# Differential attention's second product with the probabilities as weights, and its epilogue token-major

### What is the reference?

```python
s = jnp.einsum('bqhcd,bkhcd->bhcqk', qi, k).astype(jnp.float32) * sm_scale
...
bias = jnp.where(dist >= 0, -slopes[:, None, None] * dist.astype(jnp.float32), -jnp.inf)
p = jax.nn.softmax(s + bias[None, :, None], axis=-1)             # (b, H, 2, Q, L)
a = p[:, :, 0] - lam * p[:, :, 1]
return jnp.einsum('bhqk,bkhd->bqhd', a.astype(v.dtype), v)
...
o = rms_norm(o, subln_w) * (1.0 - lam_init)
```

### What does the change do?

V is stored token-major with 64 channels per head and a 65th column of ones. In the second product a block of 128 keys by 128 queries of the probabilities is the weight, and the 65 columns of V move; each matmul of up to 512 columns becomes up to four of 65, into one PSUM region per 128 queries. The result has the queries on the partitions. After a head, the divisor's reciprocal is taken (8 per partition), one component's is multiplied by minus lambda, both are multiplied in, and GpSimd adds the two components. After two heads GpSimd squares, VectorE sums, GpSimd takes the power -1/2 and scales; four transposes bring the pair back to channel-major, and ScalarE writes it out with the norm's weight as scale. One more buffer for probabilities is there (`ptx`).

```diff
+    def recip(self, out, in_):
+        self.op('dve', lambda e: e.reciprocal(out, real(in_)), [in_], [out], 0.165 + width(in_) / 960.0)
...
-    vb = sb("v", [128, NT, 2, 3, 64], BF16)
+    vb = sb("v", [128, NT, 4, 66], BF16)
+    ptx = sb("pt", [128, 2, 512], BF16)
...
-        PT = [aq.alloc([2, 512], BF16)]
+        PT = [ptx, aq.alloc([2, 512], BF16)]
...
             for c in range(2):
-                P.mm(acc[:, c, c0:c1], vaug(kb, hd), pt[:, c, c0:c1], start=fst, stop=fin)
+                for qb in range(c0 // 128, c1 // 128):
+                    P.mm(acc[:, c, qb * 65:qb * 65 + 65], pt[:, c, qb * 128:qb * 128 + 128], vb[:, kb, hd, 0:65],
+                         start=fst and qb == 0, stop=fin and qb == 3)
...
-            P.copy('dve', oV[rv], acc[rv])
-            P.act(lnS[rv], acc[rsum_], AF.Ln)
+            k = hd % 2
+            av = acc[:, :, 0:260].rearrange("p c (q e) -> p c q e", e=65)
+            r = rsm[:, k, 0:8].rearrange("p (c q) -> p c q", c=2)
+            P.recip(r, av[:, :, :, 64])
+            P.ts('dve', r[:, 1, :], r[:, 1, :], neglam, None, op0=ALU.mult)
+            P.tt('dve', oV[k], av[:, :, :, 0:64], r.unsqueeze(3).to_broadcast([128, 2, 4, 64]), ALU.mult)
+            P.tt('pool', oo[:, :, k, :], oV[k][:, 0], oV[k][:, 1], ALU.add)
 
         def att_pair_end(s, pr):
-            P.act(lnS, lnS, AF.Exp, scale=-1.0)
-            P.tt('dve', oV, oV, lnS, ALU.mult)
-            P.stt(oo, oV[:, 1, :], neglam, oV[:, 0, :], ALU.mult, ALU.add)
+            fl = lambda ap: ap.rearrange("p q k d -> p (q k) d")
+            ss = ssb[:, pr, :]
             P.tt('pool', osq, oo, oo, ALU.mult)
+            P.rsum(ss, fl(osq))
+            P.ts('dve', ss, ss, 1.0 / 64, EPS, op0=ALU.mult, op1=ALU.add)
+            P.tt('pool', ss, ss, neghalf.to_broadcast([128, 8]), ALU.pow)
+            P.tt('pool', fl(ob), fl(oo), ss.unsqueeze(2).to_broadcast([128, 8, 64]), ALU.mult)
             b = P.tile(m2)
-            P.mm(b, bd64b, osq)
-            P.act(ors, b, AF.Ln, scale=1.0 / 64, bias=EPS)
-            P.act(ors, ors, AF.Exp, scale=-0.5)
-            P.stt(mixT[:, s, 6 + pr, :], oo, subc, ors, ALU.mult, ALU.mult)
+            pt = b[:, 0:256].bitcast(BF16).rearrange("p (j t) -> p j t", j=4)
+            P.begin()
+            for qb in range(4):
+                P.transpose(pt[:, qb, :], ob[:, qb].rearrange("p k d -> p (k d)"), identb)
+            P.end()
+            P.act(mixT[:, s, 6 + pr, :], b[:, 0:256].bitcast(BF16), AF.Identity, scale=subc)
```

More of the change, by code:

```diff
@@ L696, in build @@
     kT = sb("k", [128, 2, L], BF16)
-    vb = sb("v", [128, NT, 2, 3, 64], BF16)
+    vb = sb("v", [128, NT, 4, 66], BF16)
+    ptx = sb("pt", [128, 2, 512], BF16)
+    rsm = sb("rsm", [128, 2, 8], F32)
+    ssb = sb("ssb", [128, 2, 8], F32)
     actr = sb("act", [128, NACT, 512], BF16)
@@ L750, in build @@
     P.memset('dve', neghalf, -0.5)
-    P.memset('dve', vb[:, :, :, 1, :], 1.0)
-    def vaug(t, h):
-        return vb[:, t, h // 2, h % 2:h % 2 + 2, :].rearrange("p u d -> p (u d)")
+    P.memset('dve', vb[:, :, :, 64:65], 1.0)
     def load_params(li):
@@ L890, in mixing @@
             mm8(b[:, 0:260], lambda dc: hT[:, h, s, dc, tl], lambda dc: wV[:, dc, :], [vb[:, T], dtr])
-            pv = b[:, 0:256].rearrange("p (a u d) -> p a u d", a=2, u=2)
-            for u in range(2):
-                P.copy('act' if t % 2 else 'dve', vb[:, T, :, 2 * u, :], pv[:, :, u, :])
+            P.copy('act' if t % 2 else 'dve', vb[:, T, :, 0:64], h4(b[:, 0:256]))
             P.tt('dve', dtr[:, t * 4:t * 4 + 4], b[:, 256:260], rowp[:, RP_DTB:RP_DTB + 4], ALU.add)
@@ L1163, in mixing @@
             load_w(wO[k], w_out_d[li][:, 512 * k:512 * (k + 1)].rearrange("(c p) n -> p c n", p=128), 'wo%d' % k)
-        oV = aq.alloc([2, 512], F32)
+        oV = [aq.alloc([2, 4, 64], F32) for _ in range(2)]
         if first:
             aq = Bump(wx, 0, 8 * KB)
-        lnS = aq.alloc([2, 512], F32)
-        oo, ors = lnS[:, 0, :], lnS[:, 1, :]
-        osq = aq.alloc([512], BF16)
-        PT = [aq.alloc([2, 512], BF16)]
+        oo, osq = aq.alloc([4, 2, 64], F32), aq.alloc([4, 2, 64], F32)
+        ob = aq.alloc([4, 2, 64], BF16)
+        PT = [ptx, aq.alloc([2, 512], BF16)]
         PT += [view(actb, 2 * KB * k, [2, 512], BF16) for k in range(2)] if first else [view(tp, 0, [2, 512], BF16)]
@@ L1209, in att_S, with att_V @@
             return pt
-        def att_V(acc, hd, u, pt):
+        def att_V(acc, s, hd, u, pt):
             kb, c0, c1, diag, e, fst, fin = u
@@ L1214, in att_V @@
             for c in range(2):
-                P.mm(acc[:, c, c0:c1], vaug(kb, hd), pt[:, c, c0:c1], start=fst, stop=fin)
+                for qb in range(c0 // 128, c1 // 128):
+                    P.mm(acc[:, c, qb * 65:qb * 65 + 65], pt[:, c, qb * 128:qb * 128 + 128], vb[:, kb, hd, 0:65],
+                         start=fst and qb == 0, stop=fin and qb == 3)
             P.end()
         def att_head(s, hd):
-            rv, rsum_ = (lo64, hi64) if hd % 2 == 0 else (hi64, lo64)
             acc = P.tile([6], 2)
@@ L1222, in att_head @@
             for u in att_units(2 * h + s, hd):
-                pend.append((acc, hd, u, att_S(s, hd, u)))
+                pend.append((acc, s, hd, u, att_S(s, hd, u)))
                 if len(pend) > len(PT) - 1:
```

### What did one profiled run look like?

How to read it: one execution, slowest core, us unless ns; L and a number is a source line. 1 busy time by engine, 2 the same in 40 slices (tenths; PEclk the granted TensorE clock), 3 DMA queues, 4 the chain that set the end, 5 groups by cost and what they waited for, 6 DMA issues and landing times.

```text
span 1919.8 us, 23163 instructions; the slowest of 8 cores (1907.2 to 1919.8 us)
## 1 busy us (share of the span) xinstructions
PE 1786.2 (93%) x9136; PEld 774.4 (40%) x9136; DVE 1071.9 (56%) x1915; ACT 909.1 (47%) x1332; POOL 434.3 (23%) x595
## 2 busy tenths in 40 slices
PE   3897696999999999899999999799999999899998
PEld 0443232444433344344444443344444333344443
DVE  2777237667443254757666555596663432665555
ACT  2456733446576862422355557444556787211100
POOL 4337015533100011112433002153420000100000
PEclk9896587999999999999999998899999999999999
DMA  9316724133732035964052547351175200575523
GB/s 172 42 45 114 128 50 73 11 42 56 132 46 41 6 50 116 180 100 66 1 88 33 100 99 143 65 78 23 23 125 94 42 3 1 136 135 89 90 45 99
DMA packets 123452, 143.19 MB, mean 75 GB/s; under 512 B 9128, under 2 KB 91600, under 8 KB 123344
## 3 DMA queue, kind: packets, MB, share of 16 engines
q0 software_dynamic: 100912, 99.11, 35.8%
q1 hardware_dynamic: 22432, 42.61, 7.0%
HBM read 224.03 MB, written 16.78 MB: 125 GB/s over the span
## 4 chain that ended last, share of the span: by engine, by line
PE 84%; DVE 7%; ACT 5%; DMA 2%; POOL 2%; issue 1%; SPq 0%; DVEq 0%; ACTq 0%
PE ps L513 83%; DVE s_hT L551 3%; DMA s_x<-xT 2%; ACT L532 1%; ACT s_tmp L532 1%; DVE s_x L541 1%; ACT s_x L532 1%; ACT s_wx L532 1%; POOL s_mix L541 1%; PE ps L517 1%; ACT s_act L532 1%; DVE s_ring L541 1%; POOL s_x L541 1%; ACT s_sg L532 0%; DVE s_ring L551 0%
## 5 line engine op out<-in xcount | busy, mean ns | idle before, releaser
L513 PE MATMUL ps<-s_hT,s_ring 128*128 128x512 bf16 x2816 | 671.3, 382 | 12.7 <-DVE s_hT L551 7.0
L541 DVE TENSOR_TENSOR s_x<-s_x,ps 128x512 f32<-128x512 f32 (+2 forms) x496 | 318.1, 671 | 199.2 <-PE ps L513 184.0
L513 PEld LDWEIGHTS ps<-s_hT,s_ring 128*128 128x128 bf16 x2816 | 264.3, 98 | 319.1 <-issue 19.9
L513 PE MATMUL ps<-s_act,s_ring 128*128 128x512 bf16 x1408 | 336.9, 382 | 10.7 <-DVE s_act L551 4.7
L551 DVE SCALAR_TENSOR_TENSOR s_sg<-s_sg,ps 128x512 f32<-128x512 f32 x176 | 120.4, 686 | 267.4 <-ACT s_sg L532 172.0
L532 ACT ACTIVATE s_sg<-ps 128x512 f32<-128x512 f32 x176 | 104.7, 598 | 329.6 <-PE ps L513 328.6
L513 PEld LDWEIGHTS ps<-s_act,s_ring 128*128 128x128 bf16 x1408 | 132.5, 98 | 169.6 <-issue 11.6
L513 PE MATMUL ps<-s_hT,s_x 128*128 128x512 bf16 x768 | 185.1, 390 | 3.2 <-DVE s_hT L551 2.8
L532 ACT ACTIVATE s_x<-ps,s_cF 128x1024 bf16<-128x1024 f32 (+3 forms) x140 | 129.8, 927 | 78.7 <-PE ps L513 78.6
L541 POOL TENSOR_TENSOR s_x<-s_x 128x512 bf16<-128x512 f32 (+1 forms) x92 | 92.6, 1007 | 315.7 <-DVE s_x L551 244.1
L551 DVE SCALAR_TENSOR_TENSOR s_act<-s_sg,ps 128x512 bf16<-128x512 f32 x176 | 120.3, 686 | 52.6 <-PE ps L513 50.5
(11 more groups left out here) (187 smaller groups left out, 2018.8 us busy)
## 6 DMA issues: line engine op xcount, KB each, us to landing
s_ring<-ffn_w_gate POOLq DMA_DIRECT2D x20, 1024.0 KB, 14.0
s_ring<-ffn_w_down POOLq DMA_DIRECT2D x20, 1024.0 KB, 10.5
s_ring<-ffn_w_up POOLq DMA_DIRECT2D x20, 1024.0 KB, 12.9
s_x<-w_in POOLq DMA_DIRECT2D x12, 1024.0 KB, 13.6
s_x<-xT SPq DMA_DIRECT2D x16, 512.0 KB, 5.9
s_x<-xT SPq DMA_DIRECT2D x8, 1024.0 KB, 12.9
xspill<-s_x SPq DMA_DIRECT2D x8, 1024.0 KB, 11.5
s_x<-xspill SPq DMA_DIRECT2D x8, 1024.0 KB, 9.1
```

What stands on the lines that cost most here:

```text
L513: self.op('pe', lambda e: e.matmul(real(out), lhsT, rhs, start=start, stop=stop), [lhsT, rhs], [out], d if dur is None else dur)
L541: self.op(eng, lambda e: e.tensor_tensor(out, real(in0), real(in1), op), [in0, in1], [out], d)
```

### What were the times without the change?

| what | value |
|---|---|
| time, median of 3 runs | 1926.95 us (1924.96 to 2085.84) |
| the profiled execution's own time | 1921.3 us |
| its span on the slowest core | 1919.8 us |
| TensorE busy (9136 matmuls) | 1786.2 us, 93% |
| TensorE weight loads (overlap the matmuls) | 774.4 us, 40% |
| VectorE busy | 1071.9 us, 56% |
| ScalarE busy | 909.1 us, 47% |
| GpSimd busy | 434.3 us, 23% |
| chain that ended last | TensorE 84%, VectorE 7%, ScalarE 5%, DMA 2%, GpSimd 2%, issue 1% |

### Faster or slower?

Run time went down by 4.7%.

The kernel after takes 1834.12 us (median; 1833.44 us the lowest), the kernel before 1925.95 us in the same comparison: ratio 0.9531, 95% interval 0.9504 to 0.9559, so 92 us or 4.7% faster. All times from here on are of undisturbed executions, which is why one or two differ from the plain median of a run.

A forecast was written before the change was run, and what follows sets the result against it. The prediction took TensorE, busy 93% of the span, as the bound: 51 us less in the second product, with a loss for new order and longer accumulator chain, gave 47 us as likeliest, so 1880 us, range 1848 to 1918.

The forecast's parts named there:

- The count and the cadence: Second attention product: 1976 blocks of 128 columns, counted from the first product's shapes; 28 ns each instead of 54.
- The strongest rival: Second product: each weight load costs 65 ns per block, plus one exposed after each exponential; about 1945 us; no separate chance.
- that term: TensorE time of the second attention product: 107 us becomes about 55 us, 51 us less.
- the relief of ScalarE and VectorE: Attention epilogue: ScalarE loses logarithms and exponentials, VectorE its 1024-wide copies and products; no size given.
- Outside that stage these are off the path: Beyond layer 0's first half, which lacks filler, vector-engine changes were claimed not to count; no size given.
- the gain per block double: First half of layer 0, at clock 0.56: gain per block may double, part lost to waits on exponentials.
- a new order and the longer chain that releases the accumulator: Whole kernel: a loss allowed for within the 40 to 60 us total gain; no separate size given.

### Why was the prediction too small?

**Main cause, as measured.** The change made the kernel 92 us faster, where the prediction had 47 as likeliest. About 39 us are TensorE's time in the second product: with 128 columns moving in place of 65, in the order of the kernel after, it took 1873 us against 1834. The rest, more than half, is time beside the columns, for which the prediction had a small loss. The profiled executions, whose spans differ by 88 us, show where it lies, divided at the start of the first SwiGLU matmul. Ahead of that start is the first mixing, the only stage in which no SwiGLU matmuls fill TensorE: 307.3 us before, 272.0 after, and with 128 columns put back 274.5, so 33 of its 35 us are not the columns. The rest of the kernel took 1612.5 us before, 1559.9 after, and 1597.0 with 128 columns put back, so some 15 of these 53 us are not the columns.

**The count and the cadence were right.** The prediction read 1976 blocks of 128 columns from the first product's shapes and the cadence from four 64-column matmuls elsewhere in the trace (28 ns). The trace after has 1976 small matmuls at 31 ns; a weight load of 128x128 before each is hidden. The strongest rival, that the loads would cost 65 ns per block and make the kernel 1945 us, did not happen.

**The size of that term was a little high.** Forecast were 51 us; with 31 ns it is 1976 x (54 - 31) ns = 45 us, and undoing it cost 39 us. The relation was nearly one for one from the other side too: in the kernel before, leaving out 32 us of this product's columns gave 28 us. In these two kernels TensorE is busy for 93 and 94% of the span, and its time there is nearly the kernel's time.

**The step that failed: all that is not columns was put at nothing or at a loss.** The prediction named the relief of ScalarE and VectorE, but gave it no term: "Outside that stage these are off the path", it said of all but the first mixing, and for the first mixing it only let the gain per block double. Then it took a few us off for "a new order and the longer chain that releases the accumulator". The runs show 33 us in the first mixing and 15 us behind it in the place of that loss.

**In the first mixing the chain that releases the accumulator became shorter for TensorE, not longer.** In the kernel before, the matmuls by V of the next head could not start until ScalarE's logarithm had read the divisors out of the accumulators: at six ends of a head there TensorE was idle for 13.4 us in sum. In the kernel after VectorE alone reads them, and waits of that kind come to 0.9 us in the whole kernel. That is most of the 14.6 us by which TensorE's idle time in the first mixing fell (79.2 to 64.6 us). The rest of the 35 us is busy time, 228.1 to 207.4 us, at a mean granted clock of 0.82 before and 0.86 after; 3.3 us of it are the columns. This is read from the two traces. No run put the logarithm back into its old place, and the order stays a rival: in the kernel before, 5 us more of scheduling priority for attention brought the end of the first mixing 50 us forward, though 82 matmuls moved behind it and the whole kernel gained only 9 us. Other rivals were tried and are not the cause: the old ScalarE load put back behind each head, beside that chain, moved the end of the first mixing by 0.7 us, a later place of attention by 4.4 us, and without the additional buffer for probabilities the kernel was 13 us faster still.

**Behind the first mixing ScalarE is not off the path either, but its price in this change is open.** With the old epilogue's logarithms and exponentials put back on ScalarE, as scratch work that the scheduler planned for, the kernel took 1874 us, 40 more, of which 38.7 behind the first mixing. In a window with attention of the second mixing (490 to 540 us) ScalarE is then busy 43.4 of 50 us and TensorE 40.9, against 36.4 and 48.7 without it. The filler could not help, because TensorE takes its instructions in the order laid down: matmuls of the scores waited 14.9 us for exponentials into two of the probability buffers, against 3.3 us without the load, and the SwiGLU matmuls behind them waited as well. The granted clock followed: in that window TensorE idled for 3.8 of the 10 us from 505 to 515 us, and the clock fell from 1.0 to 0.5. But the relief was not worth 40 us in this change, or something else in it cost the difference: beside the columns only 15 us were gained there, and in the kernel before, with the old load in place, TensorE was busy 49.4 of 50 us in a window in which ScalarE was busy 38.4. The put-back run has an order of its own and the load in another place than the old epilogue; how much of the 40 us is load was not separated. With both put back, the 128 columns and the load, the kernel took 1910 us, near the 1922 of the kernel before; that is in part chance, for it is 30 us faster than the kernel before in the first mixing and 19 us slower behind it. An order without room for the load was far worse: put back without telling the scheduler, the same load cost 88 us.

**Table loads are part of that relief.** 98 loads became 64, at 1283 ns each, 44 us of ScalarE's 107 us; the prediction did not see them. The load time is what the Trainium skill states, page "ScalarE: Activation LUTs", section "What ACT_TABLE_LOAD costs" (about 1283 ns); the rows agree. What the loads are worth in the kernel's time was not separated.

### What carries over to other kernels?

A mean busy share under half does not put an engine off the path in a stage that the matmuls wait for: look at windows of that stage, see whether the engine is near full there, and look for an instruction of it that holds back the next matmul, before its relief is priced at nothing. When one operand of a product is narrow (here 64 columns and the ones), let it move and make the wide one the weight: 31 ns per block in place of 54, with the loads hidden. Where a scheduler lays down the order, put the cost back with and without telling it, since the same load cost 40 us planned and 88 us unplanned. And when costs put back add up to nearly the whole gain, compare stage by stage: here the sum agreed to 12 us, while the two parts of the kernel were 30 us off one way and 19 us the other.

### What was not expected of the hardware?

Weight loads that show 98 ns each in the records cost nothing visible between matmuls of 65 columns that follow each other at 31 ns, though each has new weights. And the same instructions and buffers in another order moved the time by 9 us in the kernel before (1913 against 1922 us) and by 4 us in the kernel after (1830 against 1834 us); without the additional buffer, and so in another order again, it was 13 us. Differences of some 10 us in kernels with such an order should not be given a cause without a run that keeps the order.
